# A transformer trunk on one core: each feed-forward sublayer's first down block by seven products for eight, and VectorE's order at a pair's end

**Profiler page.** How to read it: one execution, slowest core, us unless ns; L and a number is a source line. 1 busy time by engine, 2 the same in 40 slices (tenths; PEclk the granted TensorE clock), 3 DMA queues, 4 the chain that set the end, 5 groups by cost and what they waited for, 6 DMA issues and landing times.

```text
span 2666.4 us, 37236 instructions
## 1 busy us (share of the span) xinstructions
PE 2613.0 (98%) x14260; PEld 2435.6 (91%) x14260; DVE 1563.0 (59%) x2834; ACT 1014.1 (38%) x1676; POOL 1783.9 (67%) x936
## 2 busy tenths in 40 slices
PE   8999999999999999999999999999999999999998
PEld 8899999899979899999898999998899798999998
DVE  5645545679866544554764445547766576455455
ACT  4233433444343233343432433344344342334333
POOL 2579999668443679999536899984211335799995
PEclk9999999999999999999999999999999999999999
DMA  3222322322312122233311222242001221223223
GB/s 122 66 77 80 102 72 95 115 93 99 122 56 96 56 80 80 87 91 99 135 72 64 88 87 73 102 143 75 15 18 32 72 79 65 78 80 103 72 87 127
DMA packets 65408, 223.63 MB, mean 84 GB/s; under 512 B 8400, under 2 KB 11984, under 8 KB 65232
## 3 DMA queue, kind: packets, MB, share of 16 engines
q1 hardware_dynamic: 57840, 198.54, 22.5%
q10 hardware_dynamic: 7392, 22.71, 2.3%
HBM read 206.20 MB, written 12.58 MB: 82 GB/s over the span
## 4 chain that ended last, share of the span: by engine, by line
PE 80%; DVE 13%; issue 3%; ACT 2%; POOL 1%; ACTq 1%; DMA 0%; SPq 0%; DVEq 0%; POOLq 0%
PE ps L1216 26%; PE ps L1218 26%; PE ps L1217 26%; DVE raw_sum L2054 2%; DVE sum L2054 1%; POOL pacc L1203 1%; DVE y L2061 1%; DVE x L2072 1%; PE ps L1359 1%; PE ps L1516 1%; ACTq L1709 1%; DVE y L2078 1%; DVE ps L1941 1%; DVE pair L1885 1%; POOL w_lo L1144 0%
## 5 line engine op out<-in xcount | busy, mean ns | idle before, releaser
L1144 POOL TENSOR_TENSOR w_lo<-w_stage,w_hi 128x1024 fp32r<-128x1024 f32 (+1 forms) x491 | 1113.8, 2295 | 575.8 <-ACT w_hi L1582 568.0
L1216 PE MATMUL ps<-xn,w_hi 128*128 128x384 f32 x1920 | 643.9, 335 | 2.3 <-issue 1.6
L1217 PE MATMUL ps<-xn,w_hi 128*128 128x384 f32 x1920 | 642.2, 334 | 0.0
L1218 PE MATMUL ps<-xn,w_lo 128*128 128x384 f32 x1920 | 641.8, 334 | 0.0
L1582 ACT ACTIVATE w_hi<-w_stage 128x1024 fp32r<-128x1024 f32 (+1 forms) x491 | 472.4, 989 | 358.0 <-POOL w_stage L1155 160.1
L1216 PEld LDWEIGHTS ps<-xn,w_hi 128*128 128x128 f32 x1920 | 360.4, 188 | 5.5 <-issue 4.7
L1217 PEld LDWEIGHTS ps<-xn,w_hi 128*128 128x128 f32 x1920 | 360.4, 188 | 0.8
L1218 PEld LDWEIGHTS ps<-xn,w_lo 128*128 128x128 f32 x1920 | 360.4, 188 | 0.0
L1217 PE MATMUL ps<-sum,w_hi 128*128 128x384 f32 x864 | 288.9, 334 | 0.0
L1218 PE MATMUL ps<-sum,w_lo 128*128 128x384 f32 x864 | 288.9, 334 | 0.0
L1216 PE MATMUL ps<-sum,w_hi 128*128 128x384 f32 x864 | 288.6, 334 | 0.0
(11 more groups left out here) (252 smaller groups left out, 4880.0 us busy)
## 6 DMA issues: line engine op xcount, KB each, us to landing
w_stage<-weights SPq DMA_DIRECT2D x335, 512.0 KB, 3.6
x_kept<-x ACTq DMA_DIRECT2D x18, 512.0 KB, 2.6
x<-x_kept ACTq DMA_DIRECT2D x18, 512.0 KB, 7.1
g_pre<-rows SPq DMA_DIRECT2D x7, 512.0 KB, 4.7
spread_w<-spread_in SPq DMA_DIRECT2D x6, 576.0 KB, 6.0
late_spread_w<-spread_in SPq DMA_DIRECT2D x6, 576.0 KB, 5.9
x<-x_in SPq DMA_DIRECT2D x6, 512.0 KB, 8.0
g_post<-rows SPq DMA_DIRECT2D x6, 512.0 KB, 3.9
```

The lines of the kernel that those rows point to most:

```text
L1144: pool.tensor_tensor(w_lo[:, s, 0:n], w_stage[:, s, 0:n], w_hi[:, s, 0:n].bitcast(F32), ALU.subtract).then_inc(w_split, 1)
L1216: pe.matmul(out, a[0], m[0], start=start, stop=False, skip_group_check=chained)
L1217: pe.matmul(out, a[0], m[1], start=False, stop=False, skip_group_check=chained)
L1218: return pe.matmul(out, a[1], m[0], start=False, stop=stop, skip_group_check=chained)
```

**Old kernel.**

- median of 3 runs: 2669.23 us (2669.1 to 2670.66)
- the profiled execution's own time: 2668.37 us
- its span in the profile: 2666.4 us
- TensorE granted clock, mean: 0.998
- TensorE matmul busy: 2613.0 us, 98%, 14260 matmuls
- VectorE busy: 1563.0 us, 59%
- ScalarE busy: 1014.1 us, 38%
- GpSimd busy: 1783.9 us, 67%
- 30 to 95 us (plain chunks of the first sublayer): TensorE, VectorE, ScalarE, GpSimd: 65.00, 38.95, 22.02, 18.85 us
- 96 to 162 us (first down block, first pair): the same: 64.78, 32.66, 19.23, 43.37 us
- 225 to 265 us (end of a pair, a mixed block): the same: 39.45, 25.39, 13.87, 37.36 us

**Reference program.**

```python
def swiglu(x, w_gate, w_up, w_down):          # w_gate, w_up 1024 x 2816, w_down 2816 x 1024
    return (jax.nn.silu(x @ w_gate) * (x @ w_up)) @ w_down

def encoder_layer(x, ...):                    # layer 0: mixer_fn = conv_module, layer 1: mla
    x = x + 0.5 * rms_norm(swiglu(rms_norm(x, pre1), wg1, wu1, wd1), post1)
    x = x + rms_norm(mixer_fn(rms_norm(x, mix_pre_g), *mixer_params), mix_post_g)
    x = x + 0.5 * rms_norm(swiglu(rms_norm(x, pre2), wg2, wu2, wd2), post2)
    return x
```

**Modification.** Block 0 (chunks 0 to 3) joins `MIXED`, so that its down product takes the seven products too. Its hidden blocks come from the plain `take`, which now writes the operands A11, A12, A22, S1, S2 and what S3 and S4 are made from. The first product of a y block copies instead of adding, since block 0 is the first. The sums of the input's blocks move among the 21 results, and the order of the ring's slots is adapted. At the end of a pair of every mixed block VectorE does `low(2)` after the sum and the gate of the last product, and the subtraction for S4 is a step of its own (part 6), in a block's second pair behind the first result's addition into y. Gaps in the diff are the buffers, the semaphores and how they are counted.

```diff
@@ -30,7 +30,7 @@
 FFN_BLOCKS = ((0, 4), (4, 2), (6, 4), (10, 4), (14, 4), (18, 4))
 PLAIN = 4
-MIXED = (6, 10, 14)
+MIXED = (0, 6, 10, 14)
 FFNS = [b for b, kind in enumerate(SUBS) if kind == "ffn"]
 ROW_BLOCKS = ((0, 4), (4, 4))
 HEAD_BLOCKS = ((0, 3), (3, 1), (4, 4))
@@ -107,9 +107,9 @@
 UNIT0, SLOT, LOADED, UNIT, SUM_NO = [], [], [], {}, {}
 MIX_AT = {}
-FIRST_TURN = (1, 0, 0, 1, 0, 0)
-FIRST_SLOTS = [((3, 0, 2, 1), (4, 6, 7, 5)) if b == 2 else ((0, 1, 2, 3), (4, 5, 6, 7)) for b in range(len(SUBS))]
-MIX_AHEAD = 5.0
+FIRST_TURN = (0, 0, 0, 0, 0, 0)
+FIRST_SLOTS = [((0, 1, 2, 3), (6, 4, 5, 7)) if b == 2 else ((0, 1, 2, 3), (4, 5, 6, 7)) for b in range(len(SUBS))]
+MIX_AHEAD = (4.0, 5.0, 5.0, 5.0)
 def place_units():
@@ -215,7 +215,7 @@
          ("A22", "T4", (0, 1, 2), False, 3, 0))
-MIX_SUMS_BEHIND = {(0, 0): (1,), (0, 1): (2,), (0, 2): (3,), (2, 0): (4,), (2, 1): (5,)}
+MIX_SUMS_BEHIND = {(0, 0): (6, 1), (0, 1): (2,), (0, 2): (3,), (2, 0): (4,), (2, 1): (5,)}
 MIX_BLOCKS = ("A21", "A12", "A11", "A22")
@@ -226,7 +226,8 @@
 SUM_STEPS = [(1, "h"), (1, "l"), (1, "s"), (3, "h"), (3, "l"), (3, "s"), (1, "p"), (2, "h"),
              (2, "l"), (2, "s"), (3, "p"), (2, "p"), (4, "h"), (4, "l"), (4, "s"), (4, "p")]
-SUMS_BEHIND = {2: (0,), 3: (1, 2), 4: (3, 4, 5), 5: (6, 7, 8), 6: (9, 10, 11), 9: (12,), 12: (13,), 15: (14,), 18: (15,)}
+SUMS_BEHIND = {2: (0,), 3: (1, 2), 4: (3, 4, 5), 5: (6, 7), 6: (8, 9, 10)}
+SUMS_BEHIND_MIX = {(2, 2): (11,), (3, 2): (12,), (4, 2): (13,), (5, 1): (14,), (6, 0): (15,)}
 SUMS_READY = {i: SUM_STEPS.index((i, "p")) + 1 for i in range(1, 5)}
...
@@ -386,7 +387,10 @@
                 if t == 2:
                     s.free(u, "out", d + 1)
                 for part in MIX_SUMS_BEHIND.get((i, t), ()):
-                    s.add(0, "mix_sum", b, c0 + 2, part)
+                    if n > 0 or part in (4, 5):
+                        s.add(0, "mix_sum", b, c0 + 2, part)
+                for k in SUMS_BEHIND_MIX.get((i, t), ()) if n == 0 else ():
+                    s.add(0, "block_sum", b, k)
                 s.weights()
     def last_down(b):
@@ -577,7 +581,7 @@
                     for g in range(2):
                         products(b, c, g)
                     if mixed(c):
-                        for part in range(4) if c == c0 else (0,):
+                        for part in (0, 6, 1, 2, 3) if c == c0 else (0,):
                             s.add(0, "mix_sum", b, c, part)
                 if mixed(c0):
                     mixes(b, n)
@@ -585,8 +589,6 @@
                     for h in range(2):
                         for t in range(TILES):
                             down(b, n, t, h, TILES * h + t)
-                            for k in SUMS_BEHIND.get(8 + TILES * h + t, ()) if n == 0 else ():
-                                s.add(0, "block_sum", b, k)
             last_down(b)
         elif kind == "conv":
             first = [(c, half) for half in range(2) for c in range(2)]
...
@@ -1328,15 +1345,19 @@
                 c0 = FFN_BLOCKS[n][0]
-                no, p = mix_no(b, c0), work.pairs[b, c0 + 2, 1] // 2
+                no = mix_no(b, c0)
                 a, w, banks, first, _, _ = MIXES[i]
                 u = UNIT["mix", b, c0, w]
                 if t == 0:
                     pe.wait_ge(w_split, SPLITS[u])
-                    if a[0] == "A":
-                        pe.wait_ge(pair_done, work.lows[p] + {"A12": 1, "A11": 2, "A22": 3}[a])
+                    if a[0] == "A" and n == 0:
+                        pe.wait_ge(up_done, work.q[b, PLAIN - 1 if a == "A22" else PLAIN - 2, 1] + 1)
+                    elif a[0] == "A":
+                        pe.wait_ge(pair_done, work.lows[work.pairs[b, c0 + 2, 1] // 2] + {"A12": 1, "A11": 2, "A22": 3}[a])
                     else:
                         pe.wait_ge(mix_lo, 7 * no + {"S2": 3, "S1": 4, "S4": 6, "S3": 7}[a])
+                if n == 0 and (i, t) == (0, 2):
+                    pe.wait_ge(act_done, work.q[b, PLAIN - 1, 1] + 1)
                 before_ = {1: 0, 2: 1, 4: 2, 5: 3, 6: 4}.get(i)
                 if before_ is not None:
                     pe.wait_ge(y_done, work.d[b, n, before_, t] + 1)
@@ -1595,10 +1616,20 @@
                     act.activation(act_out[:, q % 2, 0:HALF], ps[:, bank, 0:HALF], ACT.Silu).then_inc(act_done, 1)
             def take(b, c, half, q):
-                c0 = max(s for s, _ in FFN_BLOCKS if s <= c)
-                act.wait_ge(prod_done, ffn_no(b, q) + 1)
-                act.activation(hid[:, 0, c - c0, cols(half)], ps[:, 2 * (q % 2) + 1, 0:HALF], ACT.Copy
-                               ).then_inc(h_hi, 1)
+                f, e, up_ps = FFNS.index(b), c // 2, ps[:, 2 * (q % 2) + 1, 0:HALF]
+                if half == 0:
+                    act.wait_ge(prod_done, ffn_no(b, q) + 1)
+                    act.activation((raw_a12 if c % 2 else raw_a11)[e], up_ps, ACT.Copy).then_inc(kept, 1)
+                    act.activation(mix["A12" if c % 2 else "A11"][:, 0, e, :], up_ps, ACT.Copy).then_inc(h_hi, 1)
+                elif c % 2 == 0:
+                    act.wait_ge(prod_done, ffn_no(b, q) + 1)
+                    act.activation(raw_a21, up_ps, ACT.Copy).then_inc(kept, 1)
+                else:
+                    act.wait_ge(first_raw, 4 * f + 2 * e + 1)
+                    act.activation(mix["A22"][:, 0, e, :], up_ps, ACT.Copy).then_inc(h_hi, 1)
+                    act.wait_ge(first_raw, 4 * f + 2 * e + 2)
+                    act.activation(mix["S2"][:, 0, e, :], up_ps, ACT.Copy).then_inc(mix_hi, 1)
+                    act.activation(mix["S1"][:, 0, e, :], ps[:, 6, 0:HALF], ACT.Copy).then_inc(mix_hi, 1)
             def winograd(b, c, g, i, m):
                 no = m // 2
...
@@ -1903,13 +1934,32 @@
                 return [stat[:, which, t, i:i + 1] for i in range(8)]
             def take(b, c, half, q):
-                c0 = max(s for s, _ in FFN_BLOCKS if s <= c)
-                up_ps = ps[:, 2 * (q % 2) + 1, 0:HALF]
+                f, e, up_ps, p11 = FFNS.index(b), c // 2, ps[:, 2 * (q % 2) + 1, 0:HALF], ps[:, 6, 0:HALF]
+                hi = 7 * mix_no(b, c) + 2 * e
                 dve.wait_ge(act_done, q + 1)
                 dve.tensor_tensor(up_ps, act_out[:, q % 2, 0:HALF], up_ps, ALU.mult).then_inc(prod_done, 1)
-                dve.wait_ge(h_hi, ffn_no(b, q) + 1)
-                dve.tensor_tensor(hid[:, 1, c - c0, cols(half)], up_ps, hid[:, 0, c - c0, cols(half)].bitcast(F32),
-                                  ALU.subtract).then_inc(up_done, 1)
+                if half == 0:
+                    dve.wait_ge(kept, hi_no(b, q) + 1)
+                    dve.wait_ge(h_hi, hi_no(b, q) + 1)
+                    block = mix["A12" if c % 2 else "A11"]
+                    dve.tensor_tensor(block[:, 1, e, :], up_ps, block[:, 0, e, :].bitcast(F32), ALU.subtract).then_inc(up_done, 1)
+                elif c % 2 == 0:
+                    dve.wait_ge(kept, hi_no(b, q) + 1)
+                    dve.tensor_tensor(raw_s3[:, e, :], raw_a11[e], up_ps, ALU.subtract).then_inc(up_done, 1)
+                else:
+                    dve.wait_ge(prod_done, ffn_no(b, q) + 1)
+                    dve.tensor_tensor(p11, up_ps, raw_a21, ALU.add).then_inc(first_raw, 1)
+                    dve.wait_ge(h_hi, hi_no(b, q) + 1)
+                    dve.tensor_tensor(mix["A22"][:, 1, e, :], up_ps, mix["A22"][:, 0, e, :].bitcast(F32), ALU.subtract)
+                    dve.wait_ge(up_done, q)
+                    dve.tensor_tensor(up_ps, up_ps, raw_s3[:, e, :], ALU.subtract).then_inc(first_raw, 1)
+                    dve.wait_ge(mix_hi, hi + 1)
+                    dve.tensor_tensor(mix["S2"][:, 1, e, :], up_ps, mix["S2"][:, 0, e, :].bitcast(F32), ALU.subtract
+                                      ).then_inc(mix_lo, 1)
+                    dve.wait_ge(mix_hi, hi + 2)
+                    dve.tensor_tensor(mix["S1"][:, 1, e, :], p11, mix["S1"][:, 0, e, :].bitcast(F32), ALU.subtract
+                                      ).then_inc(mix_lo, 1)
+                    dve.tensor_tensor(ps[:, 4 + e, 0:HALF], raw_a12[e], up_ps, ALU.subtract).then_inc(up_done, 1)
             def mixed_low(b, c, o):
@@ -1951,7 +2001,7 @@
                         dve.tensor_tensor(hid[:, 1, at_, cols(half)], out_of(o), hid[:, 0, at_, cols(half)].bitcast(F32),
                                           ALU.subtract).then_inc(pair_done, 1)
-                if i == 6:
+                if i == 6 and not mixed(c):
                     low(2)
                 if i > 0:
                     dve.wait_ge(pair_full, 7 * m + i + 1)
@@ -1987,6 +2037,8 @@
                 elif i == 6:
                     dve.wait_ge(pair_sum, 7 * m + 4)
                     summed(out_of(3), first_p)
+                    if mixed(c):
+                        low(2)
                     times_gate(3)
                     low(3)
...
@@ -2002,6 +2054,7 @@
```

(29 more changed lines are left out.)

**After the run.** Change in run time: +0.91%.

The changed kernel takes 2693.34 us (median; 2692.06 to 2696.25) against 2669.23 us: slower by 24 us, ratio 1.0091, 95% interval 1.0078 to 1.0104. Its profiled execution took 2696.25 us, with a span of 2694.5 us.

The account below looks back on a forecast made before the run. TensorE, busy 98% of the span, was taken to bound the kernel. The terms -16.3 - 6 - 4 + 8.5 + 2 = -16 us took 2669.2 to about 2653 us, range 2645 to 2663.

Parts of the forecast that it names:

- Products removed, -16.3 us: Four sublayers' first down blocks on TensorE: 32.6 us plain against 28.6 us mixed, 4.1 us less each, -16.3 us.
- Waits removed at the mixed blocks, -6 us: Start of twelve present mixed blocks: TensorE's 6.6 us waiting for the first addition into y nearly all goes, -6 us.
- The 4.2 us at the plain first block's copies: First block: TensorE's waits for the copies, 4.2 us, go as well, -4 us.
- Wait added by the last take, +8.5 us in four sublayers: New first block: last chunk's take ends 5.5 us behind the last up product; TensorE stands about 2.1 us, +8.5 us overall.
- GpSimd, +2 us, from 18.9 us of work in 65 us: GpSimd's three more splits and four sums a block cost little, given 18.9 us work in 65 us before: +2 us.
- The strongest way to slower: First weight's split behind a GpSimd sum, and VectorE's chain, 7 us late per sublayer: about 2680 us; slower's chance 0.06.

**Why the prediction was wrong.**

The main cause: in the first block VectorE, not TensorE, sets the pace. Into the stretch in which it already makes sums of the input's blocks (16 steps a sublayer, 1.75 us each undisturbed, up to 3.85 us beside GpSimd), the change put a longer take, 21 results to move for 12, and the low parts for S3 and S4. With half of the sums' steps cut to a few columns the changed kernel took 2665.2 us for 2693.3: 28 of the 33 us that the new block costs over the kernel with the new VectorE order alone (2660.3 us). In that kernel TensorE waited only 4.2 us for the first blocks' copies, so there the same sums can have cost little. How much of the 28 us is the sums' own length and how much is collision with GpSimd stays open.

- *Products removed, -16.3 us.* Right as work: 72 matmuls fewer, results 1.36 us apart. TensorE's busy time fell by 3.9 us only, for the clock's reason below.
- *Waits removed at the mixed blocks, -6 us.* Right: the 6.6 us are gone, and the new order alone took the kernel from 2669.0 to 2660.3 us, 2.7 us more than forecast. The 4.2 us at the plain first block's copies went with that block.
- *Wait added by the last take, +8.5 us in four sublayers, as a chain of 5.5 us that starts with the last up product's end.* This is the step that failed: the wait came to 21.2 us (15.4 us for the first result's copy, 5.8 us for the silu). The chain was sized about right (4.7 us from its first VectorE operation, of which there are seven and not the eight counted), but its start was not at the up product's end (90.6 us): its first operation ran at 96.1 us. The last silu stood on ScalarE behind a copy that waited 6.8 us for VectorE's sum, and VectorE itself was at its sums until 95.0 us. TensorE stood 1.4 us for the silu ahead of the first product's third result, and with only that result left to hide the take behind, 3.9 us for the copy, where 2.1 us had been forecast. The trace of before showed this order already, with sums on VectorE from 90.0 to 95.3 us ahead of the last take; the plain block did not need that take's end so early. With half of VectorE's sums and three of GpSimd's cut, nothing stood in front of the silu, and TensorE stood 2.0 us at that place, about the 2.1 us forecast.
- *Only that one wait was looked at on VectorE.* The rest of its list in the block was not added up. In the changed kernel VectorE works 19.97 of the 20 us from 109 to 129 us, and TensorE waits 1.5 us more for it at the block's end, 4.6 us in all. When TensorE was kept busy through the long wait and did not lose its clock, the time stayed at 2693.4 us: it came earlier to that end and stood longer there.
- *GpSimd, +2 us, from 18.9 us of work in 65 us.* Mis-sized: TensorE waited 15.5 us for weights. The average hid that the first of the new sums runs only at 77.6 us, behind 33 us of idle time, and that the first pair's weights come late: GpSimd begins their sums at 116.0 us, behind a wait for TensorE, where it began at 97.6 us before. Yet cutting three of GpSimd's four sums of the weights alone left the time at 2692.1 us: 8.5 us of waits went, and TensorE's busy time rose by 4.9 us at a lower clock.
- *The clock was not in the sum at all.* The mean granted clock fell from 0.998 to 0.994, and 16.3 us of removed work became 3.9 us less of busy time, so about 12 us went there (0.004 of the span is 11 us).

The balance of the two profiled executions, whose spans lie 28.1 us apart (the medians 24.1): TensorE's busy time fell by 3.9 us, and its idle time rose by 32.0 us, of which 41.3 us of new and 10.8 us of old waits make 30.5. The clock's share is not shown to be a cause of its own: where the clock was kept through the long wait, TensorE waited for VectorE instead. The strongest way to slower had named the two right engines, and even its time was 13 us short.

**What to carry to other kernels.**

When the bounding engine is given less work in a stretch, add up the whole list of every other engine in that stretch, and start each chain where its engine's order lets it start, not where its data is ready. An average share over a long stretch says nothing of an engine whose work is bunched at the stretch's end. A wait of some us on TensorE can cost more than its length, since its clock may fall behind it; where another engine sets the end of the stretch, as here, keeping the clock gains nothing.

**What the runs showed of the hardware.**

VectorE's and GpSimd's operations on SBUF hold each other up, for about as long as one operation of the other engine takes. From the kernel with half of VectorE's sums cut, two of the cut operations on VectorE, 32 elements each:

```profile
88.03 0.19 DVE L2112 TENSOR_TENSOR raw_sum<-raw_sum 128x32 f32<-128x32 f32 x1
...
119.78 1.43 DVE L2112 TENSOR_TENSOR raw_sum<-raw_sum 128x32 f32<-128x32 f32 x1
```

The first began in the gap between two of GpSimd's operations (87.94 to 88.09 us there), the second while GpSimd subtracted low parts: 0.19 and 1.43 us for the same number of elements. In the changed kernel a full sum took 1.76 or 3.82 us, and on GpSimd:

```profile
84.08 3.71 POOL L1187 TENSOR_TENSOR w_stage<-w_stage 128x1024 f32<-128x1024 f32 x1 [0.17 <-POOL w_stage L1183]
87.93 3.71 POOL L1161 TENSOR_TENSOR w_lo<-w_stage,w_hi 128x1024 fp32r<-128x1024 f32 x1
...
100.81 2.37 POOL L1161 TENSOR_TENSOR w_lo<-w_stage,w_hi 128x1024 fp32r<-128x1024 f32 x1 [0.31 <-ACT w_hi L1603]
```

3.71 us beside the sums, 2.37 us beside the take, which reads PSUM in most of its operations. The Trainium skill, page "SBUF — State Buffer", section "SBUF: two separate sides", says that a VectorE operation with two SBUF inputs and a GpSimd operation that reads SBUF share a pair of ports, held by the one that starts first for its whole instruction while the other blocks. This case's rows agree: the short operation lost 1.24 us and the full sum 2.06 us, against 2.4 us for one undisturbed subtraction on GpSimd.

TensorE's clock fell behind some waits and not behind others, and not by their length alone. In the first sublayer of the changed kernel the granted clock stayed at 1.00 behind the 2.42 us for the first pair's weights (134 to 138 us) and was 0.57 behind the 3.86 us for the copy (102 to 106 us). With half of VectorE's sums and three of GpSimd's cut it was 0.57 behind a wait of 1.98 us (98 to 102 us). The Trainium skill, page "TensorE: Matmul & The Clock Gate", section "What's actually happening", gives the two levels, 1.2 and 2.4 GHz, and says that activity releases the lower one. This case's rows agree: matmuls of 512 columns came 0.43 us apart at the one and 0.23 us apart at the other, and with 3.6 us of filler matmuls put into that 3.86 us wait the granted clock stayed at 1.00.
